# Two attention stages: the last copies of each item move from VectorE to ScalarE, and TensorE issues the next scores ahead of the transposes

## The chip, the cores and the metric

The kernel runs on one core of one Trainium2 chip. The metric is the device time of one execution in microseconds (us). Engines are named as in the profile: PE is TensorE (PEld its weight loads), DVE is VectorE, ACT is ScalarE, POOL is GpSimd, SP is SyncE.

## The reference

Two transformer blocks follow one another on 1024 latent tokens and 256 context tokens, all in float32. Most of the reference (an mLSTM branch, a mixture of experts with 16 experts, Fourier, convolution and pooling branches) isn't touched. The change lies in two attentions:

```python
# first block: 8 heads, queries are the 1024 latent tokens, keys all 1280 tokens
y_mla_l = attend(q_l, jnp.concatenate([k_c, k_l], 1), jnp.concatenate([v_c, v_l], 1))
...
# second block, two layers: 4 heads of 64
def one_block(qi):
    sc = jnp.einsum('bqkgd,bskd->bkgqs', qi, k_all, preferred_element_type=jnp.float32)
    p = jax.nn.softmax(sc, axis=-1).astype(v_all.dtype)
    return jnp.einsum('bkgqs,bskd->bqkgd', p, v_all)
```

The first layer of the second block also computes the attention of the 256 context tokens over themselves (`_context_attention`); the second layer doesn't.

## The kernel before

The program is a row of stages, each with its own buffers and semaphores, and a barrier of all engines between two of them. Three stages are instances of the two functions of the change: `attention` (tag `att`, first block) and `attention_2` (tags `at0` and `at1`, the two layers of the second block; the profile shows both as `at_`).

**Items.** Both split the work into items. An item is one head and 128 queries. `att` has 64 items (8 heads of 8). `at0` has 40 (4 heads, each 8 latent items against 1280 keys and then 2 context items against 256 keys), `at1` 32 latent items. For one item against 1280 keys:

- PE computes the scores of 128 queries by 1280 keys into three PSUM banks of `sc` (`scores`; `sc` has two such sets). In `att` that is 5 matmuls for each of the three banks (512, 512 and 256 columns), in `attention_2` 2 for each.
- DVE takes the row maximum and makes the bias of it (`maximum`, L1301 and L1304; L3178 and L3181).
- ACT computes the exponential of the whole row into `p` in SBUF and its sum (`exp`, L1251 and L3133). `p` has two buffers.
- DVE takes the reciprocal of the sum, and in `att` multiplies `p` by it (`normalise`, L1310 and L1312; it counts `p_ready`). `attention_2` scales the output instead.
- PE transposes `p` in ten blocks of 128 (`turn`), in three groups of 4, 4 and 2 blocks (`GROUPS`; a context item has one group of 2). Each group goes to one of the two PSUM banks of `tb`, alternately. ACT copies the first two groups to `pT` (`copy_turned`, L1276 and L3149), DVE the last one (`copy_last`, L1349 and L3194).
- PE multiplies `pT` by the values (`output`, 20 matmul records), one item late: the output of item n-1 is put into the same bank as the last group of item n, behind its two transposes. DVE copies it out together with that group (`copy_output`, L1340 and L3187).

`full[b]` counts the fillings of bank b of `tb`, `free[b]` its releases. So the third group of an item waits until the first group of the same item has been copied, the second group until the last group of the item before (and the output behind it) has been copied, and the first group until the second group of the item before has been.

**Order on PE before.** In `att`, for item t: wait for `p_ready`, first group, scores of item t+2, second group, third group with the output of item t-1 (L1216 to L1224). `attention_2` has the same order (`scores(n + 2)` ahead of the group `min(1, len(gs) - 1)`, so for a context item ahead of its only group). The last two items of `att` and of `attention_2` have no scores to issue.

**Order on ACT before.** For item t: the exponential of item t+1, then the copies of the first and second group of item t. As ACT doesn't copy the last group, its exponential waits for a semaphore of its own, `p_turned`, which PE counts at the last transpose of item t-1, ahead of the output matmuls.

**Order on DVE before.** For item t: maximum of item t+1, `normalise` (or the reciprocal) of item t, copy of the last group and of the output of item t-1.

**Heads.** In `att` the projections of a head (queries, keys, values) run through the same two banks `tb`. The last two items of a head (t = 6 and 7) are transposed only behind the projections of the next one (`LAG = 2`, `steps`). Ahead of the scores of a new head, PE waits for the copies of its last two value groups and for `qp_ready`, the last product of the projection on DVE. In `attention_2` ACT and DVE split the keys of heads 2 and 3 in two parts at `KEYS_1` (`split_high` L3143, `split_low` L3170) when item `2 * per_head - 2` begins; the scores of the first item of head 2 wait for that.

Of the kernel before, what the change touches and what calls it, by code (L numbers as in the profile page):

```python
# [11 lines left out]
ALU = mybir.AluOpType  # L12
ACT = mybir.ActivationFunctionType
# [1007 lines left out]
def attention(nc, g):  # L1021
# [7 lines left out]
    with Phase(nc, "att") as ph:  # L1029
# [22 lines left out]
        inv_ready, p_ready = ph.sem("inv_ready"), ph.sem("p_ready")  # L1052
        p_turned = ph.sem("p_turned")
        cs_in, y_out, y_gated = ph.sem("cs_in"), ph.sem("y_out"), ph.sem("y_gated")
# [42 lines left out]
        with nc.Block() as block:  # L1097
# [42 lines left out]
            def _(pe):  # L1140
# [45 lines left out]
                def turn(head, t, c, more=None):  # L1186
                    def make(b):
                        t0, tn = GROUPS[c]
                        for k in range(tn):
                            mm = pe.transpose(tb[:, b, k * P:(k + 1) * P],  # L1190
                                              p[:, t % 2, (t0 + k) * P:(t0 + k + 1) * P], g.ident[:])
                        if more:
                            mm.then_inc(p_turned, 1)
                            mm = more(b)
                        return mm
                    b, earlier = turn_use(head, t, c)
                    wait_count(pe, free[b], earlier)
                    make(b).then_inc(full[b], 1)
# [11 lines left out]
                def one(head, j, first):  # L1210
                    project(head, j)
                    if first:
                        for t in range(LAG):
                            scores(head, t, j)
                    for h, t in steps(head, first):
                        pe.wait_ge(p_ready, h * LT + t + 1)  # L1216
                        turn(h, t, 0)
                        scores(head, (t + LAG) % LT, j)
                        turn(h, t, 1)
                        if first and t == 0:  # L1220
                            turn(h, t, 2)
                        else:

                            pj = j if h is head and t > 0 else 1 - j  # L1224
                            turn(h, t, 2, output(before(h, t)[1], pj))
# [13 lines left out]
            def _(act):  # L1239
# [4 lines left out]
                def exp(head, t):  # L1244
                    act.wait_ge(bias_ready, head * LT + t + 1)
                    if isinstance(head, int) and head == 0 and t == 2:
                        b, earlier = turn_use(0, 0, TURN - 1)
                        act.wait_ge(full[b], earlier + 1)
                    else:
                        wait_count(act, p_turned, head * LT + t - 2)  # L1250
                    act.activation(p[:, t % 2, :], sc[:, t % 2].rearrange("p b n -> p (b n)")[:, 0:N_ALL], ACT.Exp,  # L1251
# [19 lines left out]

                def copy_turned(head, t, c):
                    t0, tn = GROUPS[c]
                    b, earlier = turn_use(head, t, c)
                    act.wait_ge(full[b], earlier + 1)
                    act.activation(pT[:, t % 2, t0:t0 + tn, :].rearrange("p t d -> p (t d)"),  # L1276
                                   tb[:, b, 0:tn * P], ACT.Copy).then_inc(free[b], 1)

                def one(head, j, first):
# [3 lines left out]
                    for h, t in steps(head, first):  # L1283
                        exp(*after(h, t))
                        copy_turned(h, t, 0)
                        copy_turned(h, t, 1)

                over_heads(act, one)
                last = HEADS - 1
                for t in range(LT - LAG, LT):  # L1290
                    if t + 1 < LT:
                        exp(last, t + 1)
                    for c in range(TURN - 1):
                        copy_turned(last, t, c)

            @block.vector
            def _(dve):
# [40 lines left out]

                def copy_output(b, head, t):
                    return dve.tensor_copy(g.yT[:, ds(head, 1), t * P:(t + 1) * P].rearrange("p o n -> p (o n)"),  # L1340
                                           tb[:, b, 2 * P:3 * P])

                def copy_last(head, t, first=False):
                    t0, tn = GROUPS[TURN - 1]
                    b, earlier = turn_use(head, t, TURN - 1)
                    dve.wait_ge(full[b], earlier + 1)
                    if not (first and t == 0):
                        copy_output(b, *before(head, t)).then_inc(y_out, 1)
                    dve.tensor_copy(pT[:, t % 2, t0:t0 + tn, :].rearrange("p t d -> p (t d)"), tb[:, b, 0:tn * P]).then_inc(free[b], 1)  # L1349

                def one(head, j, first):
# [3 lines left out]
                    for h, t in steps(head, first):  # L1355
                        maximum(*after(h, t))
                        normalise(h, t)
                        if t != LT - LAG and not (first and t == 0):
                            copy_last(*before(h, t), first)
                    copy_last(head, LT - LAG - 1, first)  # L1360

                over_heads(dve, one)
                last = HEADS - 1
                for t in range(LT - LAG, LT):
                    if t + 1 < LT:
                        maximum(last, t + 1)
                    normalise(last, t)
                    if t > LT - LAG:
                        copy_last(last, t - 1)
                copy_last(last, LT - 1)  # L1370
                b, earlier = use(last, USES + LAG * TURN)
                dve.wait_ge(full[b], earlier + 1)
                copy_output(b, last, LT - 1).then_inc(y_out, 1)


# [1587 lines left out]
def attention_2(nc, g, l, last, prefetch):  # L2963
# [5 lines left out]
    with Phase(nc, f"at{l}") as ph:  # L2969
# [13 lines left out]
        names = ("scored", "maxed", "bias_ready", "exped", "inv_ready", "raw_in", "high", "low", "y_done",  # L2983
                 "cleared", "y_turned", "pool_high", "pool_low", "first_in", "p_turned")
        scored, maxed, bias_ready, exped, inv_ready, raw_in, high, low, y_done, cleared, y_turned, pool_high, pool_low, first_in, p_turned = (
            ph.sem(n) for n in names)
# [42 lines left out]
        with nc.Block() as block:  # L3029
# [31 lines left out]
            def _(pe):  # L3061
                def turn(n, srcs, more=None):
# [5 lines left out]
                    if more is not None:  # L3068
                        mm.then_inc(p_turned, 1)
                        mm = output(b, more)  # L3070
# [26 lines left out]
                scores(1)  # L3097
                for n, (h, q0, keys) in enumerate(items):
                    pe.wait_ge(exped, n + 1)
                    gs = groups(keys)  # L3100
                    for c, (t0, tn) in enumerate(gs):

                        if c == min(1, len(gs) - 1) and n + 2 < len(items):
                            scores(n + 2)
                        more = n - 1 if c == len(gs) - 1 and n else None
# [18 lines left out]
            def _(act):  # L3124
                def exp(n):
                    h, q0, keys = items[n]
                    act.wait_ge(bias_ready, n + 1)
                    if n == 2:
                        m = first_use[1] - 1
                        act.wait_ge(full[m % 2], m // 2 + 1)  # L3130
                    if n > 2:
                        act.wait_ge(p_turned, n - 2)
                    act.activation(p[:, n % 2, 0:keys], sc[:, n % 2].rearrange("p b n -> p (b n)")[:, 0:keys], ACT.Exp,  # L3133
# [12 lines left out]

                def copy_turned(m, dst, w):
                    act.wait_ge(full[m % 2], m // 2 + 1)
                    act.activation(dst, tb[:, m % 2, 0:w], ACT.Copy).then_inc(free[m % 2], 1)  # L3149

# [5 lines left out]
                for n in range(len(items)):  # L3156
                    if n in splits_at:
                        split_high(splits_at[n])
                    if n + 1 < len(items):
                        exp(n + 1)  # L3160
                    for c, (t0, tn) in enumerate(groups(items[n][2])[:-1]):
                        copy_turned(first_use[n] + c, pT[:, n % 2, t0:t0 + tn, :].rearrange("p t d -> p (t d)"), tn * P)

            @block.vector
            def _(dve):
# [17 lines left out]

                def copy_output(b, n):
                    h, q0, _ = items[n]
                    dve.wait_ge(inv_ready, n + 1)
                    return dve.tensor_scalar(y[h // 2][:, q0 // P, half(h)], tb[:, b, 2 * P:2 * P + HD], inv[:, n % 4:n % 4 + 1],  # L3187
                                             None, ALU.mult)

                def copy_last(n):  # L3190
                    t0, tn = groups(items[n][2])[-1]
                    m = first_use[n + 1] - 1
                    dve.wait_ge(full[m % 2], m // 2 + 1)
                    ins = dve.tensor_copy(pT[:, n % 2, t0:t0 + tn, :].rearrange("p t d -> p (t d)"), tb[:, m % 2, 0:tn * P])  # L3194
                    if n:
                        ins = copy_output(m % 2, n - 1)
                    ins.then_inc(free[m % 2], 1)

                split_low(KEYS_0)
                split_low(QUERIES_0)  # L3200
                maximum(0)
                for n, (h, q0, keys) in enumerate(items):
# [5 lines left out]
                    dve.reciprocal(inv[:, n % 4:n % 4 + 1], total[:, n % 4:n % 4 + 1]).then_inc(inv_ready, 1)  # L3208
                    if n:
                        copy_last(n - 1)  # L3210
                copy_last(len(items) - 1)
                end = first_use[-1]
                dve.wait_ge(full[end % 2], end // 2 + 1)
                copy_output(end % 2, len(items) - 1).then_inc(y_done, 1)
                for n, (t, c0, cn) in enumerate(ends):
# [460 lines left out]
```

## Time and profile before

| | |
|---|---|
| median of 3 runs | 3709.26 us |
| lowest and highest | 3706.31 and 3710.91 us |
| profiled execution: time and span | 3706.31 us, 3704.5 us |
| PE busy | 3318.3 us (90%), 17029 matmuls |
| DVE busy | 1888.2 us (51%) |
| ACT busy | 1409.6 us (38%) |
| POOL busy | 680.0 us (18%) |
| HBM | 123 GB/s over the span |
| items of `att`, from the first scores | about 652 to 1241 us of the span |
| `at0` | about 2728 to 2911 us |
| `at1` | about 3399 to 3568 us |

The profiled execution is one of the three runs, and the fastest of them. Times of rows are microseconds from the start of its span. Busy time of PE is modelled from pipelined matmuls: a matmul's duration overlaps the next one's, so what a matmul costs is read from start to start.

### The profile page before, as it was taken

Reading aid. Unit: us, or ns where it says so; the run is one execution under the profiler, and the core shown is the slowest. Engines: PE = TensorE matmul, PEld = TensorE weight load, DVE = VectorE, ACT = ScalarE, POOL = GpSimd, SP = SyncE. Lnnn points to the kernel's source line nnn. Section 1 sums busy time; section 2 is a strip of 40 time slices with the busy share of each in tenths; the row PEclk is TensorE's granted clock in tenths of the full one; section 3 lists DMA queues with packets and bytes.
Section 4 is the critical chain, followed back from the end, with each engine's and each line's share of the span. In section 5 each row is a group of like instructions: output and inputs, shape, how many; then the busy total and the mean of one; then the engine's idle time right before and its main releaser. Section 6 shows DMA issues by size and latency. Waiting matters only on the chain. (4 is left out here: it accounts for less than half of the span.)

```text
span 3704.5 us, 42919 instructions
## 1 busy us (share of the span) xinstructions
PE 3318.3 (90%) x17029; PEld 2697.5 (73%) x17029; DVE 1888.2 (51%) x2598; ACT 1409.6 (38%) x1928; POOL 680.0 (18%) x446
## 2 busy tenths in 40 slices
PE   6989998999999699794999999599989894998989
PEld 3767775778778577573787787488878684886967
DVE  3356775444444354646888887514325433252543
ACT  4222232333333244432777776421135304112530
POOL 2100001021112244201555545300000003000000
PEclk8999999999999899896999999699999997999999
DMA  5426554110010131325999997411130023112102
GB/s 185 117 91 199 165 177 163 32 42 25 25 32 18 57 111 56 126 102 223 368 388 381 379 389 254 148 50 37 32 107 15 24 91 108 53 46 79 46 23 80
DMA packets 247537, 467.30 MB, mean 126 GB/s; under 512 B 25327, under 2 KB 136944, under 8 KB 247340
## 3 DMA queue, kind: packets, MB, share of 16 engines
q1 hardware_dynamic: 232904, 410.88, 32.2%
q0 software_dynamic: 14112, 53.51, 4.4%
q8 instruction: 140, 2.29, 0.3%
q14 instruction: 57, 0.47, 0.0%
q10 hardware_dynamic: 324, 0.15, 0.0%
HBM read 406.12 MB, written 51.03 MB: 123 GB/s over the span
## 5 line engine op out<-in xcount | busy, mean ns | idle before, releaser
L2378 DVE TENSOR_TENSOR exp_wl<-wts_raw,exp_wh 128x2048 fp32r<-128x2048 f32 x144 | 394.1, 2771 | 106.1 <-ACT exp_wh L2338 106.1
L2338 ACT ACTIVATE exp_wh<-wts_raw 128x2048 fp32r<-128x2048 f32 x192 | 368.1, 1919 | 196.1 <-PE exp_gate L2267 64.2
L2680 PE MATMUL pr_ps<-l_h_high,pr_wh 128*128 128x512 f32 (+1 forms) x896 | 336.0, 375 | 20.2 <-DVE pr_wl L2819 20.2
L2681 PE MATMUL pr_ps<-l_h_low,pr_wh 128*128 128x512 f32 (+1 forms) x896 | 330.7, 369 | 0.0
L2682 PE MATMUL pr_ps<-l_h_high,pr_wl 128*128 128x512 f32 (+1 forms) x896 | 329.8, 368 | 0.0
L726 PE MATMUL in_ps<-iw_h_high,in_wh 128*128 128x512 f32 (+1 forms) x696 | 274.8, 395 | 13.9 <-DVE in_wl L904 13.9
L2236 POOL TENSOR_TENSOR exp_wl<-wts_raw,exp_wh 128x2048 fp32r<-128x2048 f32 x48 | 229.1, 4774 | 265.2 <-ACT exp_wh L2338 265.2
L727 PE MATMUL in_ps<-iw_h_low,in_wh 128*128 128x512 f32 (+1 forms) x696 | 264.5, 380 | 0.0
L728 PE MATMUL in_ps<-iw_h_high,in_wl 128*128 128x512 f32 (+1 forms) x696 | 264.0, 379 | 0.0
L2819 DVE TENSOR_TENSOR pr_wl<-pw_raw,pr_wh 128x512 fp32r<-128x512 f32 x88 | 60.1, 691 | 358.3 <-ACT pr_wh L2741 357.0
L2680 PEld LDWEIGHTS pr_ps<-l_h_high,pr_wh 128*128 128x128 f32 x896 | 170.4, 190 | 51.8 <-DVE pr_wl L2819 20.9
L2681 PEld LDWEIGHTS pr_ps<-l_h_low,pr_wh 128*128 128x128 f32 x896 | 170.3, 190 | 30.4 <-issue 2.4
L2682 PEld LDWEIGHTS pr_ps<-l_h_high,pr_wl 128*128 128x128 f32 x896 | 170.1, 190 | 28.4
L1301 DVE TENSOR_REDUCE att_st<-att_sc 128x1 f32<-128x1280 f32 x64 | 95.5, 1491 | 165.7 <-PE att_sc L142 165.5
L726 PEld LDWEIGHTS in_ps<-iw_h_high,in_wh 128*128 128x128 f32 x696 | 133.1, 191 | 50.3 <-DVE in_wl L904 14.3
L2741 ACT ACTIVATE pr_wh<-pw_raw 128x512 fp32r<-128x512 f32 x88 | 54.9, 630 | 275.5 <-PE pr_ps L2682 268.9
L142 PE MATMUL at_tb<-at_v,at_pT 128*128 128x64 f32 x1312 | 157.0, 275 | 1.4 <-DVE at_y L3187 1.4
L142 PEld LDWEIGHTS at_tb<-at_v,at_pT 128*128 128x128 f32 x1312 | 154.6, 194 | 1.7 <-DVE at_y L3187 1.7
L142 PE MATMUL att_tb<-att_pT,att_v 128*128 128x128 f32 x1280 | 154.1, 276 | 0.8 <-DVE att_pT L1349 0.8
L727 PEld LDWEIGHTS in_ps<-iw_h_low,in_wh 128*128 128x128 f32 x696 | 132.9, 191 | 28.8 <-issue 5.1
L728 PEld LDWEIGHTS in_ps<-iw_h_high,in_wl 128*128 128x128 f32 x696 | 132.6, 191 | 25.2
L1276 ACT ACTIVATE att_pT<-att_tb 128x512 f32<-128x512 f32 x128 | 76.5, 598 | 192.6 <-PE att_tb L1190 192.6
(514 smaller groups left out, 7485.3 us busy)
## 6 DMA issues: line engine op xcount, KB each, us to landing
wts_raw<-in_w_e_gate SPq DMA_DIRECT2D x64, 1024.0 KB, 9.6
wts_raw<-in_w_e_up SPq DMA_DIRECT2D x64, 1024.0 KB, 9.1
wts_raw<-in_w_e_down SPq DMA_DIRECT2D x64, 1024.0 KB, 7.6
in_mw<-in_w_mod SPq DMA_DIRECT2D x80, 512.0 KB, 4.4
pw_raw<-in_w_in SPq DMA_DIRECT2D x88, 256.0 KB, 2.9
iw_raw<-in_w_in SPq DMA_DIRECT2D x74, 256.0 KB, 4.7
mod_w<-in_w_mod SPq DMA_DIRECT2D x4, 2048.0 KB, 12.0
wo_w<-in_w_out SPq DMA_DIRECT2D x2, 4096.0 KB, 21.2
```

Of the source, the lines that this page charges most:

```text
L142: mm = nc.tensor.matmul(out, lhsT, rhs, start=n == 0, stop=n == last)
L726: nc.tensor.matmul(out, wh[:, slot, k, :], hi, start=h == 0 and k == 0, stop=False)
L727: nc.tensor.matmul(out, wh[:, slot, k, :], lw, start=False, stop=False)
L728: mm = nc.tensor.matmul(out, wl[:, slot, k, :], hi, start=False, stop=h == 1 and k == KH - 1)
L1276: act.activation(pT[:, t % 2, t0:t0 + tn, :].rearrange("p t d -> p (t d)"), tb[:, b, 0:tn * P], ACT.Copy).then_inc(free[b], 1)
L1301: dve.tensor_reduce(st[:, t % 2, 0:1], sc[:, t % 2].rearrange("p b n -> p (b n)")[:, 0:N_ALL], AX.X, ALU.max).then_inc(maxed, 1)
L2236: pool.tensor_tensor(wl[:, POOL_SLOT], raw[:, m % RAW_RING], wh[:, POOL_SLOT].bitcast(F32), ALU.subtract).then_inc(low_pool, 1)
L2338: act.activation(wh[:, m % RING], raw[:, m % RAW_RING], ACT.Copy).then_inc(high, 1)
L2378: dve.tensor_tensor(wl[:, m % RING], raw[:, m % RAW_RING], wh[:, m % RING].bitcast(F32), ALU.subtract).then_inc(low, 1)
L2680: nc.tensor.matmul(out, wh[:, slot, k, :], hi, start=h == 0 and k == 0, stop=False)
L2681: nc.tensor.matmul(out, wh[:, slot, k, :], lw, start=False, stop=False)
L2682: mm = nc.tensor.matmul(out, wl[:, slot, k, :], hi, start=False, stop=h == 1 and k == KH - 1)
```

## The change

It has four parts, the same in both functions:

1. The copies that DVE did for the last group and the output (`copy_last`, `copy_output`) are done by ACT, as a third `copy_turned` of each item. In `att` ACT copies the output first and then the last group, in `attention_2` the group first and then the output, with the reciprocal as the `scale` of the activation.
2. The semaphore `p_turned` and the waits on it in `exp` are gone: ACT's exponential of item t+1 stands behind ACT's own copy of the last group of item t-1.
3. PE issues the scores of item t+2 first, ahead of the wait for `p_ready` (or `exped`) and of all three groups of item t, where they stood between the first and the second group.
4. At the end of each stage ACT copies the last output.

```diff
@@ att, PE @@
                     for h, t in steps(head, first):
+                        scores(head, (t + LAG) % LT, j)
                         pe.wait_ge(p_ready, h * LT + t + 1)
                         turn(h, t, 0)
-                        scores(head, (t + LAG) % LT, j)
                         turn(h, t, 1)
@@ att, ACT @@
                 def exp(head, t):
                     act.wait_ge(bias_ready, head * LT + t + 1)
-                    if isinstance(head, int) and head == 0 and t == 2:
-                        b, earlier = turn_use(0, 0, TURN - 1)
-                        act.wait_ge(full[b], earlier + 1)
-                    else:
-                        wait_count(act, p_turned, head * LT + t - 2)
...
-                def copy_turned(head, t, c):
+                def copy_turned(head, t, c, output_of=None):
                     t0, tn = GROUPS[c]
                     b, earlier = turn_use(head, t, c)
                     act.wait_ge(full[b], earlier + 1)
+                    if output_of:
+                        copy_output(b, *output_of).then_inc(y_out, 1)
                     act.activation(pT[:, t % 2, t0:t0 + tn, :].rearrange("p t d -> p (t d)"),
                                    tb[:, b, 0:tn * P], ACT.Copy).then_inc(free[b], 1)
+
+                def copy_output(b, head, t):
+                    return act.activation(g.yT[:, ds(head, 1), t * P:(t + 1) * P].rearrange("p o n -> p (o n)"),
+                                          tb[:, b, 2 * P:3 * P], ACT.Copy)
...
                         exp(*after(h, t))
                         copy_turned(h, t, 0)
                         copy_turned(h, t, 1)
+                        copy_turned(h, t, 2, None if first and t == 0 else before(h, t))
@@ att, DVE @@
                         maximum(*after(h, t))
                         normalise(h, t)
-                        if t != LT - LAG and not (first and t == 0):
-                            copy_last(*before(h, t), first)
-                    copy_last(head, LT - LAG - 1, first)
@@ attention_2, PE @@
                 for n, (h, q0, keys) in enumerate(items):
+                    if n + 2 < len(items):
+                        scores(n + 2)
                     pe.wait_ge(exped, n + 1)
                     gs = groups(keys)
                     for c, (t0, tn) in enumerate(gs):
-                        if c == min(1, len(gs) - 1) and n + 2 < len(items):
-                            scores(n + 2)
@@ attention_2, ACT @@
                     act.wait_ge(bias_ready, n + 1)
-                    if n == 2:
-                        m = first_use[1] - 1
-                        act.wait_ge(full[m % 2], m // 2 + 1)
-                    if n > 2:
-                        act.wait_ge(p_turned, n - 2)
...
+                def copy_output(b, n):
+                    h, q0, _ = items[n]
+                    act.wait_ge(inv_ready, n + 1)
+                    return act.activation(y[h // 2][:, q0 // P, half(h)], tb[:, b, 2 * P:2 * P + HD], ACT.Copy,
+                                          scale=inv[:, n % 4:n % 4 + 1])
+
-                def copy_turned(m, dst, w):
+                def copy_turned(m, dst, w, output_of=None):
                     act.wait_ge(full[m % 2], m // 2 + 1)
-                    act.activation(dst, tb[:, m % 2, 0:w], ACT.Copy).then_inc(free[m % 2], 1)
+                    ins = act.activation(dst, tb[:, m % 2, 0:w], ACT.Copy)
+                    if output_of is not None:
+                        ins = copy_output(m % 2, output_of)
+                    ins.then_inc(free[m % 2], 1)
@@ attention_2, DVE @@
                     dve.wait_ge(exped, n + 1)
                     dve.reciprocal(inv[:, n % 4:n % 4 + 1], total[:, n % 4:n % 4 + 1]).then_inc(inv_ready, 1)
-                    if n:
-                        copy_last(n - 1)
-                copy_last(len(items) - 1)
```

No matmul, no element and no transfer is added or removed. For each item one or two copies change their engine, and the order of each engine's program changes as shown.

## Rows read from the trace of the kernel before

**Rows 1.** Busy time by stretch: length, then each engine, clock, DMA share, GB/s.

```profile
1100.00:1130.00 30.00, 29.71 (x208) 27.17 (x209) 13.75 (x26) 12.41 (x20) 9.64 (x4) 1.00 0.21 71
2788.00:2815.00 27.00, 26.94 (x222) 25.58 (x221) 13.89 (x32) 16.85 (x27) 0.00 (x0) 1.00 0.01 1
3475.00:3480.00 5.00, 3.31 (x22) 2.49 (x21) 4.72 (x7) 1.80 (x4) 0.00 (x0) 1.00 0.45 91
3480.00:3485.00 5.00, 4.45 (x27) 4.48 (x27) 1.18 (x5) 2.40 (x4) 3.39 (x2) 0.66 0.07 14
```

**Rows 2.** Timeline of PE, one item of att: start us, duration us, instruction.

```profile
880.13 0.66 PE L1190 MATMUL att_tb<-g_ident,att_p 128*128 128x128 f32 x4
880.54 0.47 PE L142 MATMUL att_sc<-att_kh,att_qh 128*128 128x512 f32 x1
...
883.53 0.82 PE L1190 MATMUL att_tb<-g_ident,att_p 128*128 128x128 f32 x6
884.18 2.40 PE L142 MATMUL att_tb<-att_pT,att_v 128*128 128x128 f32 x20
886.53 0.65 PE L1190 MATMUL att_tb<-g_ident,att_p 128*128 128x128 f32 x4
```

**Rows 3.** Timeline of DVE behind that item's output.

```profile
886.73 0.29 DVE L1340 COPY g_yT<-att_tb 128x128 f32 x1 [0.33 <-PE att_tb L142]
```

**Rows 4.** Timeline of PE and ACT, last items of att (no scores left).

```profile
1222.90 2.40 PE L142 MATMUL att_tb<-att_pT,att_v 128*128 128x128 f32 x20
1228.69 2.42 PE L1190 MATMUL att_tb<-g_ident,att_p 128*128 128x128 f32 x10 [3.40 <-DVE att_p L1312]
...
1233.77 0.60 PE L1190 MATMUL att_tb<-g_ident,att_p 128*128 128x128 f32 x4
...
1235.36 2.40 PE L142 MATMUL att_tb<-att_pT,att_v 128*128 128x128 f32 x20
...
1234.41 0.60 ACT L1276 ACTIVATE att_pT<-att_tb 128x512 f32<-128x512 f32 x1 [3.18 <-PE att_tb L1190]
```

**Rows 5.** Timeline of DVE: the last copy of att.

```profile
1241.07 0.29 DVE L1340 COPY g_yT<-att_tb 128x128 f32<-128x128 f32 x1 [2.65 <-PE att_tb L142]
```

**Rows 6.** Timeline of ACT and PE, start of att: first exponential, first output.

```profile
657.46 1.33 ACT L1251 ACTIVATE att_p<-att_sc,att_st 128x1280 f32<-128x1280 f32 x1 [3.66 <-DVE att_st L1304]
...
673.30 2.40 PE L142 MATMUL att_tb<-att_pT,att_v 128*128 128x128 f32 x20
```

**Rows 7.** Timeline of PE and ACT behind a head's projections in att.

```profile
873.83 0.65 PE L1190 MATMUL att_tb<-g_ident,att_p 128*128 128x128 f32 x4 [0.78 <-DVE att_p L1312]
...
873.08 0.38 ACT L1242 ACTIVATE att_v<-att_tb 128x256 f32<-128x256 f32 x1 [0.30 <-PE att_tb L142]
873.36 1.32 ACT L1251 ACTIVATE att_p<-att_sc,att_st 128x1280 f32<-128x1280 f32 x1
```

**Rows 8.** Timeline of PE in at0: three outputs in a row.

```profile
2764.27 2.34 PE L142 MATMUL at_tb<-at_v,at_pT 128*128 128x64 f32 x20
...
2768.71 2.34 PE L142 MATMUL at_tb<-at_v,at_pT 128*128 128x64 f32 x20
...
2772.52 2.34 PE L142 MATMUL at_tb<-at_v,at_pT 128*128 128x64 f32 x20
```

**Rows 9.** Timeline of DVE in at0, behind the second of those outputs.

```profile
2771.09 0.42 DVE L3194 COPY at_pT<-at_tb 128x256 f32<-128x256 f32 x1 [1.02 <-PE at_tb L142]
```

**Rows 10.** Timeline of ACT and PE in at0, first latent item of head 1.

```profile
2785.33 1.42 ACT L3133 ACTIVATE at_p<-at_sc,at_st,l_rq 128x1280 f32<-128x1280 f32 x1 [2.10 <-DVE at_st L3181]
...
2786.74 1.07 ACT L3149 ACTIVATE at_pT<-at_tb 128x512 f32<-128x512 f32 x2
...
2787.71 0.56 PE L142 MATMUL at_tb<-at_v,at_pT 128*128 128x64 f32 x4
```

**Rows 11.** Timeline of PE and ACT in at1 where the keys are split.

```profile
3473.47 2.34 PE L142 MATMUL at_tb<-at_v,at_pT 128*128 128x64 f32 x20
...
3473.95 1.26 ACT L3143 ACTIVATE at_kh<-at_raw 128x1280 fp32r<-128x1280 f32 x1
```

More of the change, by code:

```diff
@@ L1052, in attention @@
         inv_ready, p_ready = ph.sem("inv_ready"), ph.sem("p_ready")
-        p_turned = ph.sem("p_turned")
         cs_in, y_out, y_gated = ph.sem("cs_in"), ph.sem("y_out"), ph.sem("y_gated")
@@ L1191, in make @@
                                               p[:, t % 2, (t0 + k) * P:(t0 + k + 1) * P], g.ident[:])
[L1192 to L1195, printed above, removed]
+                        return more(b) if more else mm
                     b, earlier = turn_use(head, t, c)
@@ L1292, in _ @@
                         exp(last, t + 1)
-                    for c in range(TURN - 1):
-                        copy_turned(last, t, c)
+                    for c in range(TURN):
+                        copy_turned(last, t, c, (last, t - 1) if c == TURN - 1 else None)
+                b, earlier = use(last, USES + LAG * TURN)
+                act.wait_ge(full[b], earlier + 1)
+                copy_output(b, last, LT - 1).then_inc(y_out, 1)
             @block.vector
@@ L1337, in split @@
                                       ALU.subtract).then_inc(qp_ready, 1)
[L1339 to L1349, printed above, removed]
                 def one(head, j, first):
@@ L1367, in _ @@
                     normalise(last, t)
[L1368 to L1373, printed above, removed]
 def natural(u):
@@ L2983, in attention_2 @@
         names = ("scored", "maxed", "bias_ready", "exped", "inv_ready", "raw_in", "high", "low", "y_done",
-                 "cleared", "y_turned", "pool_high", "pool_low", "first_in", "p_turned")
-        scored, maxed, bias_ready, exped, inv_ready, raw_in, high, low, y_done, cleared, y_turned, pool_high, pool_low, first_in, p_turned = (
+                 "cleared", "y_turned", "pool_high", "pool_low", "first_in")
+        scored, maxed, bias_ready, exped, inv_ready, raw_in, high, low, y_done, cleared, y_turned, pool_high, pool_low, first_in = (
             ph.sem(n) for n in names)
@@ L3068, in turn @@
                     if more is not None:
-                        mm.then_inc(p_turned, 1)
                         mm = output(b, more)
@@ L3160, in _ @@
                         exp(n + 1)
-                    for c, (t0, tn) in enumerate(groups(items[n][2])[:-1]):
-                        copy_turned(first_use[n] + c, pT[:, n % 2, t0:t0 + tn, :].rearrange("p t d -> p (t d)"), tn * P)
+                    gs = groups(items[n][2])
+                    for c, (t0, tn) in enumerate(gs):
+                        copy_turned(first_use[n] + c, pT[:, n % 2, t0:t0 + tn, :].rearrange("p t d -> p (t d)"), tn * P,
+                                    n - 1 if c == len(gs) - 1 and n else None)
+                end = first_use[-1]
+                act.wait_ge(full[end % 2], end // 2 + 1)
+                copy_output(end % 2, len(items) - 1).then_inc(y_done, 1)
             @block.vector
@@ L3182, in maximum @@
                                       ALU.mult, ALU.mult).then_inc(bias_ready, 1)
[L3184 to L3194, printed above, removed]
-                    if n:
-                        ins = copy_output(m % 2, n - 1)
-                    ins.then_inc(free[m % 2], 1)
                 split_low(KEYS_0)
@@ L3208, in _ @@
                     dve.reciprocal(inv[:, n % 4:n % 4 + 1], total[:, n % 4:n % 4 + 1]).then_inc(inv_ready, 1)
-                    if n:
-                        copy_last(n - 1)
-                copy_last(len(items) - 1)
-                end = first_use[-1]
-                dve.wait_ge(full[end % 2], end // 2 + 1)
-                copy_output(end % 2, len(items) - 1).then_inc(y_done, 1)
                 for n, (t, c0, cn) in enumerate(ends):
```

## The prediction

> **What bounds the kernel now.** I read the page first (PE is busy for 90% of the span, DVE for 51%), then the busy time by stretch inside the three stages, then the timelines of PE, ACT and DVE over single items. In a steady stretch of `att` PE is busy for 29.71 of 30 us, in `at0` for 26.94 of 27, both at a granted clock of 1.00, which is the 2.4 GHz level; DVE and ACT are busy for 41% to 62% [rows 1]. So in the steady part PE sets the time, and nothing that DVE or ACT is relieved of can shorten it. The reader is to see in the timeline that one item of `att` goes without a gap from first group to first group, 880.13 to 886.53, 6.40 us (another item takes 6.30, 873.83 to 880.13 [rows 2, 7]; I use 6.35). It is made of the first group 0.41, the scores 2.99, the six other transposes 0.65, and the output with the next start 2.3. In `at0` output follows output after 4.44 us, and after 3.81 us where the scores issued are those of a short context item [rows 8]. PE waits only at edges: 3.40 us ahead of the last items of `att` [rows 4], at the start, and behind projections, 0.78 us in the case shown [rows 7].
>
> **What the order of before hides.** The third group of an item needs the bank of the first group, so it waits for ACT's copy of that one. Before, the scores of 2.99 us lie between them and hide it. Where there are none, the cost is in the trace already: in the last item of `att` the first group starts at 1233.77, its copy on ACT at 1234.41 (+0.64) and takes 0.60, and the output starts at 1235.36, which is 0.95 behind the start of that copy, 1.59 behind the first group [rows 4]. With nothing to wait for, the ten transposes take 0.41 + 0.65 = 1.06 us [rows 2]. The change makes this the rule: the scores now stand ahead of all three groups. They hide the copy of the last group, which ACT finishes some 0.5 us after the output's end; the copy of the first group has lost its cover. **Cost of part 3: 1.59 - 1.06 = 0.53 us** for an item of `att`; I take 0.50, as the hand-overs scatter by some hundredths. Bounds: 0.40 (copy start and release each a few hundredths quicker) and 0.60.
>
> **Is ACT in time for it in att?** An output is ready for copying 886.73 - 884.18 = 2.55 us behind its start [rows 2, 3]. ACT then has two short copies and the exponential of the next item but one. A 256-wide copy on ACT takes the place of 0.28 us (873.08 to 873.36 [rows 7]); the 128-wide one has no row on ACT. Its bounds are nothing and 0.28; I take 0.15 for `att`, since its duration should lie below the 0.38 of the 256-wide copy by some 0.1. The exponential blocks ACT for 1.32 us (1.33 with its overlap [rows 6]). So ACT is free at 2.55 + 0.43 + 1.32 = 4.3, and the first group's copy is due at 2.3 + 2.99 + 0.64 = 5.9. There are 1.6 us to spare; the waits that part 2 takes away and puts behind copies cost nothing here.
>
> **Edges of att.** *Start:* PE waits for DVE, which puts the maximum of item 1 and the product of item 0 ahead of the transposes. Now it issues the scores of item 2 as soon as the first exponential is done, at 657.46 + 1.4 = 658.9. From there 2.99 + 0.64 + 0.95, twice, gives a first output at 668.1 instead of 673.30 [rows 6]: **-5.2**. *Behind the projections of the 7 later heads:* the scores start at the release of the last value copy, 873.46 + 0.07, rather than at 873.83; from there to the output 2.99 + 1.59 = 4.58 instead of 0.41 + 2.99 + 0.65 = 4.05, so +0.2 for such an item, 7 of them **+1.5**. *End:* DVE held the maximum of the last item behind a copy that waited for an output, hence the 3.40 us [rows 4]. That is gone. From the output at 1222.90: exponential and copies let the next output start at 2.55 + 0.43 + 1.32 + 0.95 = 5.25 us, the one after it at 2.55 + 0.43 + 0.95 = 3.93, and from there two copies (3.1), the last output matmuls (2.5) and its copy (0.3) are 5.9: 15.1 us against 1241.07 + 0.29 - 1222.90 = 18.5 [rows 4, 5]: **-3.4**. *Steady items:* 64 less 2 at the start, 7 and 2 at the end is 53, times 0.50: **+26.5**. Stage `att`: **+19.4**.
>
> **attention_2: here ACT's chain closes.** The scores are short there. From the start of an output: the last group and the output can be copied after 2771.09 - 2768.71 = 2.38 us [rows 8, 9]; then come the two short copies; then the exponential, behind which the next copy starts 1.41 later (2785.33 to 2786.74); then that copy's third group and the next output, 2787.71 - 2786.74 = 0.97 behind its start [rows 10]. The two copies: 0.28 for the group, and for the 64-wide output with a `scale` read from memory I take 0.22: about 0.1 less than 0.28 by width, and 0.09 more for the pointer, which is by how much the exponential of `att` (constant scale, 1.33 [rows 6]) is quicker than this one (1.42 [rows 10]). Together 0.50. Bounds: 0.28, where the second costs nothing, and 0.75. The sum is 2.38 + 0.50 + 1.41 + 0.97 = 5.26 us from output to output, against 4.44: **+0.82**. The path over PE alone is the item of before with the ten transposes (1.06 [rows 2]) replaced by their exposed form: 4.44 - 1.06 + 0.64 + 0.97 = 4.99. So the chain over ACT is the longer, and with the low bound (5.04) the two are level, at +0.6 and +0.55.
>
> A price from a page: the Trainium skill, ScalarE: Activation LUTs, section What ACT_TABLE_LOAD costs, gives 186 ns + 0.833 ns for each element, about 93 ns more for a pointer operand and about 93 ns of overlap; that is 0.31 + 0.24 = 0.55 us for the two copies, and would add 0.05 us for each of 55 items, 2.8 us to the sum. The trace agrees on the pointer (0.09 us).
>
> Counting: +0.82 for items with full scores both before and behind, 4 of head 0 and 5 of each other head in `at0`, 27 in `at1`, 46 items: **+37.7**. Items whose scores are those of a context item, or that have none but still an exponential behind them: 5 items, 5.26 - 3.81 = 1.45 each, **+7.2**. The last latent item of each head in `at0` has an exponential of 256 columns in its chain. By the two lengths of copies, 0.60 for 512 and 0.38 for 256 columns [rows 4, 7], 1024 columns less are 0.87 less, so 0.54 instead of 1.41: 4.39 - 3.81 = 0.58, 4 times, **+2.3**. First item of a head behind context items: its exponential waits for its maximum, as before, 0; the context items themselves, 0, as their scores already stood ahead of their group and hide the copies. **Key split:** ACT began it 0.48 us behind an output's start (3473.47 to 3473.95 [rows 11]); now it stands behind the copies, at 2.38 + 0.50 = 2.88. The scores of head 2 wait for it, and in `at1` the first group now waits behind these scores: +2.4 us in each layer, **+4.8**. Starts and ends of both layers: within 0.2 of before. Both layers: **+52**.
>
> **Sum:** 19.4 + 52.0 = +71.4. The work taken from DVE is worth nothing, it lies beside PE. DMA queues, SP and POOL don't move; POOL's gate of a head waits for the output copies but has a head's time. The profiled execution took 3706.3; so 3777.7. The median of the runs shown lies 2.9 above that execution, which gives 3780.6.
>
> **Rivals.**
>
> *A. Only the first group's copy is exposed (ACT is in time in attention_2 as well).* Speaks for it that the two small copies have no row on ACT; against it that even at 0.28 the chain is level. Then 46 items cost 0.55, the 9 others 0.2 less: 3781 - 14 = 3767. Chance 0.12.
>
> *B. The clock falls.* After a stretch in which PE was busy for 3.31 of 5 us, the clock granted in the next 5 us was 0.66, a mix of the 1.2 and 2.4 GHz levels [rows 1]. The change leaves a gap of some 0.8 us in each 5.26 us, so PE is busy for 84%, which is more than those 66%. If it ran at a mean of 0.66 all through `attention_2`, 4.44 us of work would take 6.7, +1.5 more for each of 55 items: 3863. Chance 0.07. The Trainium skill, TensorE: Matmul & The Clock Gate, section A second HAM failure mode: psum-queue depth-cycling, tells of small idle times between groups of matmuls, from cycling through PSUM banks, that made the clock swing between its levels; by that rule the time would be this rival's. The trace bears on it only by the row named, where the gap was longer.
>
> *C. The edges outweigh (faster).* PE may lose nothing inside an item, if the copy of the first group is released while the second group's transposes still run. Then only the edges count: -5.2, -3.4, and 7 times 0.3, with +4.8 for the keys: 3709 - 6 = 3703. It decides below 0.1 us for each of the 108 items with exposed transposes. Against it stands the 1.59 against 1.06 of the row, which is this very sequence. Chance 0.06.
>
> *D. The change moves nothing* (loss and gain at the edges cancel, or another engine was waited for all along): 3709, chance 0.04. PE at 29.71 of 30 us speaks against it.
>
> **How the numbers follow.** Forecast 0.71. Its own range: ACT's two copies (-12 to +14), 0.40 to 0.60 in `att` (-5 to +5), a slow stretch behind each key split (up to +4): 3763 to 3801. The range given takes in rival A and something of unnamed small terms: 3748 to 3806. A measurement of this kernel can tell about 0.2%, 7.4 us, from no change. Faster 0.06 (C, whose value lies close to that bound, with what is unnamed), same 0.05 (D), slower 0.89 (forecast, A, B).
>
> **What would show it.** In the changed kernel: in `att` 1.59 us from first group to output, PE idle some 0.5 us ahead of the third group with ACT's L1276 copy as releaser, items of 6.85; the wait of 3.40 us at the end gone, the first output some 5 us earlier. In `at0` and `at1` 5.26 from output to output, ACT without idle time between the output copy and the first group's copy. I am wrong if the third group doesn't wait, if ACT's small copies take over 0.75 or under 0.28, or if the clock in these stages drops below 0.9.

## The result: 1.7% slower

The changed kernel takes 3771.06 us (median of 4 runs, 3766.44 to 3771.94), the kernel before 3708.7 us on the same chip. The ratio is 1.0168, 95% interval 1.0153 to 1.0181. The forecast was 3781, range 3748 to 3806.

The profiled execution took 3770.24 us, 63.9 more than that of before. The three stages hold nearly all of it (63.5 us). Read from the output matmuls of the timelines, in the profiled executions:

| stage | before, us | after, us | difference | forecast |
|---|---|---|---|---|
| `att`, first scores to last copy | 652.55 to 1241.36 | 651.94 to 1252.47 | +11.7 | +19.4 |
| `at0`, first to last output | 154.48 | 180.83 | +26.3 | +26 |
| `at1`, first to last output | 141.11 | 166.63 | +25.5 | +26 |
| sum | | | +63.5 | +71.4 |

First the busy time by stretch after the change (columns as in [rows 1]): steady parts of `att` and of `at0`, a part of `at0` with context items, and the end of `at1`.

```profile
1100.00:1130.00 30.00, 28.36 (x189) 23.92 (x188) 15.61 (x22) 12.63 (x25) 0.00 (x0) 1.00 0.08 23
2811.00:2830.00 19.00, 17.30 (x135) 15.97 (x134) 5.53 (x10) 10.32 (x21) 0.00 (x0) 1.00 0.00 1
2785.00:2800.00 15.00, 13.63 (x101) 12.82 (x100) 2.44 (x9) 6.45 (x17) 4.14 (x2) 0.89 0.06 13
3612.00:3624.00 12.00, 10.01 (x60) 9.22 (x58) 0.16 (x1) 4.31 (x10) 0.00 (x0) 0.72 0.00 1
```

PE no longer fills the stretch in `at0`: 17.30 of 19 us, against 26.94 of 27 [rows 1]. The granted clock stayed at 1.00 in the steady parts; in the last two rows it was lower.

Next the waits of PE over `att` (who waited for whom: us in total, times, longest), the first line before the change and the other two after it:

```profile
PE att_tb L1190 <- DVE att_p L1312: 15.4, 11, 3.4
PE att_tb L1189 <- ACT att_pT L1269: 17.2, 65, 1.1
PE att_sc L142 <- ACT att_v L1238: 4.3, 8, 0.6
```

Before, the transposes waited 15.4 us in 11 places for DVE's `att_p`; now they wait 65 times for ACT's copy, about once an item. One item of `att` in the timelines of PE and ACT:

```profile
882.83 1.03 PE L1189 MATMUL att_tb<-g_ident,att_p 128*128 128x128 f32 x8
884.12 0.44 PE L1189 MATMUL att_tb<-g_ident,att_p 128*128 128x128 f32 x2 [0.25 <-ACT att_pT L1269]
884.39 2.40 PE L142 MATMUL att_tb<-att_pT,att_v 128*128 128x128 f32 x20
886.54 0.48 PE L142 MATMUL att_sc<-att_kh,att_qh 128*128 128x512 f32 x1
...
889.52 1.04 PE L1189 MATMUL att_tb<-g_ident,att_p 128*128 128x128 f32 x8
...
891.08 2.40 PE L142 MATMUL att_tb<-att_pT,att_v 128*128 128x128 f32 x20
```

```profile
883.47 1.08 ACT L1269 ACTIVATE att_pT<-att_tb 128x512 f32<-128x512 f32 x2 [1.40 <-PE att_tb L1189]
886.92 0.28 ACT L1273 ACTIVATE g_yT<-att_tb 128x128 f32 x1 [2.36 <-PE att_tb L142]
887.09 0.38 ACT L1269 ACTIVATE att_pT<-att_tb 128x256 f32<-128x256 f32 x1
887.35 1.33 ACT L1242 ACTIVATE att_p<-att_sc,att_st 128x1280 f32<-128x1280 f32 x1
```

The first group starts at 882.83, its copy at 883.47 (+0.64), the third group waits for it until 884.12, the output starts at 884.39: 1.56 us from first group to output, where [rows 4] had 1.59. The profile calls only 0.25 us of it idle, since the modelled ends of the transposes cover the rest; read from start to start the wait is 0.5 us (1.56 against the 1.06 of [rows 2]). ACT is idle for 1.40 us ahead of the copy, so in `att` it had time. An item, from output to output, takes 884.39 to 891.08, which is 6.69 us; the mean of the 53 steady ones is 6.70.

In `at0`, two outputs in the timeline of PE, and ACT between them:

```profile
2774.19 0.41 PE L3047 MATMUL at_tb<-g_ident,at_p 128*128 128x128 f32 x2 [0.57 <-ACT at_pT L3129]
2774.44 2.34 PE L142 MATMUL at_tb<-at_v,at_pT 128*128 128x64 f32 x20
...
2779.68 2.34 PE L142 MATMUL at_tb<-at_v,at_pT 128*128 128x64 f32 x20
```

```profile
2776.82 0.38 ACT L3129 ACTIVATE at_pT<-at_tb 128x256 f32<-128x256 f32 x1 [2.28 <-PE at_tb L142]
2777.10 0.31 ACT L3124 ACTIVATE l_parts<-at_tb,at_inv 128x64 f32<-128x64 f32 x1
2777.29 1.42 ACT L3107 ACTIVATE at_p<-at_sc,at_st,l_rq 128x1280 f32<-128x1280 f32 x1
2778.59 0.21 ACT L3107 ACTIVATION_READ_ACCUMULATOR at_p<-at_sc,at_st,l_rq 128x1 f32 x1
2778.69 1.09 ACT L3129 ACTIVATE at_pT<-at_tb 128x512 f32<-128x512 f32 x2
```

This is the chain of the prediction, link by link: output to copy 2.38 (2774.44 to 2776.82), two copies 0.28 + 0.19 = 0.47 (0.50 was taken), the exponential 1.40, and 0.99 from the copy of the first group to the next output. Sum 5.24. ACT waits for the output to end (2.28 us); from there to the copy of the first group it has no idle time, and PE waits for that copy.

### The profile page after: what moved, and what is told of

Its sections match the earlier page's. It is cut to its first block and busy times, and to the rows that moved or that the text cites. A ratio compares the mean times of both kernels' runs of the same rounds, so it can differ in the third digit from the quotient of the medians.

```text
span 3768.5 us, 42746 instructions
## 1 busy us (share of the span) xinstructions
PE 3343.0 (89%) x17029; PEld 2700.8 (72%) x17029; DVE 1806.8 (48%) x2326; ACT 1456.8 (39%) x2200; POOL 679.4 (18%) x446
## 5 line engine op out<-in xcount | busy, mean ns | idle before, releaser
L3166 DVE TENSOR_REDUCE at_st<-at_sc 128x1 f32<-128x1280 f32 (+1 forms) x72 | 98.8, 1372 | 199.6 <-PE at_sc L142 199.6
L3129 ACT ACTIVATE at_pT<-at_tb 128x512 f32<-128x512 f32 (+1 forms) x200 | 97.5, 526 | 152.0 <-PE at_tb L142 150.7
```

What stands on the lines that cost most here:

```text
L3129: ins = act.activation(dst, tb[:, m % 2, 0:w], ACT.Copy)
L3166: dve.tensor_reduce(st[:, n % 2, 0:1], sc[:, n % 2].rearrange("p b n -> p (b n)")[:, 0:keys], AX.X, ALU.max).then_inc(maxed, 1)
```

## The experiments

Times are medians; the ratio is to the kernel before on the same chip, with its 95% interval. "Item" is the mean distance in us from output to output in the steady stretches of the profiled execution.

| kernel | us | ratio | item of `att` | item of `at0`, `at1` |
|---|---|---|---|---|
| before | 3708.7 to 3710.8 | | 6.35 | 4.44 |
| changed | 3771.06 | 1.0168 (1.0153 to 1.0181) | 6.70 | 5.25 |
| order_only | 3745.68 | 1.0094 (1.0077 to 1.0111) | 6.70 | 5.02 |
| copies_only | 3762.55 | 1.0136 (1.0119 to 1.0153) | 6.34 | 5.25 |
| exp_first | 3750.32 | 1.0109 (1.0092 to 1.0126) | 6.70 | 5.02 |
| groups_343 | 3763.21 | 1.0137 (1.012 to 1.0153) | 6.59 | 5.25 |
| norm_first | 3691.82 | 0.9955 (0.9942 to 0.9969) | 6.21 | 4.44 |
| combined | 3686.62 | 0.9938 (0.9924 to 0.9951) | 6.21 | 4.44 |

### order_only: part 3 alone

```diff
 # the kernel before, att and attention_2 alike
+                        scores(head, (t + LAG) % LT, j)
                         pe.wait_ge(p_ready, h * LT + t + 1)
                         turn(h, t, 0)
-                        scores(head, (t + LAG) % LT, j)
```

> Part 3 alone, in both functions: PE issues the scores first, but DVE still copies the last group and the output, and ACT's exponential still waits for p_turned. Theory (two separate costs: the exposed copy of the first group, and ACT's chain): att items take 6.71 us as in the changed kernel, the 3.40 us wait at the end of att stays, attention_2 items take 4.99 us (the path over PE alone), so about 3752 us. Rival (the exposed copy is all there is, and ACT's chain is only what fills that wait): attention_2 items take 5.25 us here as well, about 3766 us.

Measured: items 6.70 and 5.02, the wait of 3.40 us at the end of `att` kept. The median of 3745.68 is 6 us below the 3752 expected. The item behind the key split of `at1` accounts for part of it: it took 7.66 us before, in a stretch at a low clock, and 5.02 here. Timelines of PE and ACT in `at0`:

```profile
2778.91 1.03 PE L3067 MATMUL at_tb<-g_ident,at_p 128*128 128x128 f32 x8
2780.28 0.41 PE L3067 MATMUL at_tb<-g_ident,at_p 128*128 128x128 f32 x2 [0.34 <-ACT at_pT L3149]
2780.53 2.34 PE L142 MATMUL at_tb<-at_v,at_pT 128*128 128x64 f32 x20
```

```profile
2779.54 1.08 ACT L3149 ACTIVATE at_pT<-at_tb 128x512 f32<-128x512 f32 x2 [2.18 <-PE at_tb L3067]
```

ACT was idle for 2.18 us ahead of the copy; PE waits 0.34 all the same. So the exposed copy costs by itself, and in `attention_2` ACT's chain costs another 0.23 us (5.25 against 5.02).

### copies_only: parts 1, 2 and 4 alone

```diff
 # the changed kernel, att and attention_2 alike
-                        scores(head, (t + LAG) % LT, j)
                         pe.wait_ge(p_ready, h * LT + t + 1)
                         turn(h, t, 0)
+                        scores(head, (t + LAG) % LT, j)
```

> Parts 1, 2 and 4 alone: ACT makes all copies and has no p_turned, but PE keeps the order of before (scores between first and second group). Theory (ACT's chain closes by itself in attention_2, and ACT has time to spare in att): att items stay at 6.35 us, the end of att is 3.5 us shorter, attention_2 items take 5.25 us, so about 3755 us. Rival (the exposed first group is the cost and ACT is in time wherever scores cover its copy): attention_2 items stay at 4.44, about 3705 us.

Measured: `att` items 6.34, `attention_2` items 5.25. PE in `at0`, with the scores back between first and second group:

```profile
2773.15 0.60 PE L3047 MATMUL at_tb<-g_ident,at_p 128*128 128x128 f32 x4
2774.36 0.41 PE L3047 MATMUL at_tb<-g_ident,at_p 128*128 128x128 f32 x2 [0.62 <-ACT at_pT L3129]
2774.61 2.34 PE L142 MATMUL at_tb<-at_v,at_pT 128*128 128x64 f32 x20
```

The third group still waits, though scores of 1.24 us lie ahead of the second: ACT reaches the copy late. The two costs are not additive: each order alone gives its own bound (5.02 over PE, 5.25 over ACT), and the changed kernel takes the larger. The median is 8 us above what was expected, and what makes these 8 us isn't shown: the only profile is of its slowest run, 3773.1 us. In that execution `at0` is 10 us longer than in the changed kernel, which lies in the stretch around the context items of the first head:

```profile
2764.00:2775.00 11.00, 9.77 (x78) 9.00 (x78) 4.02 (x8) 6.14 (x13) 0.00 (x0) 1.00 0.65 209
2775.00:2785.00 10.00, 8.67 (x60) 8.22 (x60) 1.43 (x7) 4.59 (x11) 0.37 (x1) 0.80 0.01 2
2785.00:2795.00 10.00, 10.00 (x45) 9.61 (x44) 2.01 (x5) 1.73 (x5) 3.77 (x2) 0.50 0.33 66
```

PE was granted 0.50, the 1.2 GHz level, all through the third stretch. In the stretch before it had waited for ACT, and was busy for 8.67 of 10 us.

### exp_first: ACT's exponential out of the chain

```diff
 # the changed kernel, attention_2, ACT; p_turned is back
                     if n + 1 < len(items):
                         exp(n + 1)
+                    if n:
+                        copy_last(n - 1)
...
-                    gs = groups(items[n][2])
-                    for c, (t0, tn) in enumerate(gs):
+                    for c, (t0, tn) in enumerate(groups(items[n][2])[:-1]):
```

> The changed kernel, but in attention_2 ACT does the exponential of item n+1 ahead of its copy of the last group of item n-1, with p_turned as in the kernel before. Theory (the exponential in the chain is what makes 5.25 out of 4.99): items of at0 and at1 take 4.99 us, those with short or no scores about 4.1 instead of 5.25, about 3751 us. Rival (the two small copies on ACT themselves, or their hand-over, are the cost): items stay near 5.25, about 3771 us.

Measured: 5.02, and 4.10 where the scores are those of a context item. ACT makes the same copies as in the changed kernel; only the order differs. So it was the exponential queued behind those copies, and not the copies, that turned 5.02 into 5.25.

### groups_343: a shorter first group

```diff
 # the changed kernel, att
-        GROUPS = [(0, 4), (4, 4), (8, 2)]
+        GROUPS = [(0, 3), (3, 4), (7, 3)]
```

The output goes to the fourth quarter of its bank instead of the third, and the values of the projections are copied in the same groups.

> The changed kernel with the ten transposes of att in groups of 3, 4 and 3 instead of 4, 4 and 2 (values of the projections in the same groups). Theory (the third group waits for ACT's copy of the first): the first group ends 0.11 us earlier, its copy is 0.11 shorter, the third group has 0.11 more behind it, so 1.56 from first group to output becomes 1.46, items 6.70 become 6.60, about 3765 us. Rival (the gap is a fixed hand-over or a wait for another engine): 1.56 plus 0.11 or unchanged, 3771 us or more.

Measured: 6.59 against 6.70, as expected of a wait for a copy whose size shrank. A fixed hand-over would have left 6.70. First group to output, from its timeline of PE: 887.78 to 889.24, 1.46 us. The median, 3763.21, is near the expected 3765, but its profiled execution, again the slowest run (3770.58), had a long stretch at a clock of 0.50 in `at0`, where its code is that of the changed kernel.

```profile
887.78 1.61 PE L1189 MATMUL att_tb<-g_ident,att_p 128*128 128x128 f32 x10
889.24 2.40 PE L142 MATMUL att_tb<-att_pT,att_v 128*128 128x128 f32 x20
```

### norm_first: what was hidden in the item of before

```diff
 # the kernel before, att, DVE
-                        maximum(*after(h, t))
                         normalise(h, t)
+                        maximum(*after(h, t))
```

> The kernel before, with one swap on DVE in att: normalise of item t ahead of the maximum of item t+1. The change cost 0.36 us per item of att and not 0.50; the missing 0.14 lies between an output and what follows it (2.30 before, 2.16 after). Theory W: before, the first group waited for p_ready, because DVE's maximum stood ahead of normalise, and the profile shows no idle time for it, as the modelled end of the output covers it. Then items go from 6.35 to 6.21 us, the waits behind the projections (about 1 us each, 7 of them) go, the end gets some 1.5 shorter: about 3691 us. Rival O (an output takes 0.14 longer when transposes follow than when scores follow): items stay at 6.35, only the edges gain, about 3699 us.

Measured: items 6.21, 3691.82 us, as theory W has it. The edges came out otherwise than expected: a head's projections are 0.6 us shorter in place of 1, and the end isn't shorter at all, its wait of 3.40 us is kept; the start, for which nothing was named, is 4.5 us shorter. The timelines of PE and DVE:

```profile
872.13 2.40 PE L142 MATMUL att_tb<-att_pT,att_v 128*128 128x128 f32 x20
874.36 0.60 PE L1190 MATMUL att_tb<-g_ident,att_p 128*128 128x128 f32 x4
```

```profile
869.18 0.89 DVE L1312 TENSOR_SCALAR att_p<-att_p,att_st 128x1280 f32<-128x1280 f32 x1
```

The transposes' operand was ready at 870.07, 4.3 us before they start. The item takes 6.21 us: output 2.23, first group 0.36, and scores and other transposes as before. Before it was 2.30 and 0.41. So W holds for the 0.14 of the item, 0.07 ahead of the first group and 0.05 inside it. What theory O says is seen too, in another place: with scores behind it an output took 2.15 us in the changed kernel, 0.08 less than the 2.23 here. The changed item pays 0.54 us more from first group to output (1.56 against 0.36 + 0.66) and gets these 0.08 back. In the kernel before, the DVE row that released the first group of [rows 2] ended at 879.19 + 0.89 = 880.08, and the group started at 880.13:

```profile
879.19 0.89 DVE L1312 TENSOR_SCALAR att_p<-att_p,att_st 128x1280 f32<-128x1280 f32 x1
```

### combined: the copies on ACT, the order of before on PE, the swap on DVE

```diff
 # copies_only in att, attention_2 as before; DVE as in norm_first; PE in att:
+                        ahead = first and t < LAG
+                        if ahead:
+                            scores(head, t + LAG, j)
                         pe.wait_ge(p_ready, h * LT + t + 1)
                         turn(h, t, 0)
-                        scores(head, (t + LAG) % LT, j)
+                        if not ahead:
+                            scores(head, (t + LAG) % LT, j)
```

> att: copies on ACT (parts 1, 2 and 4), PE's order of before except that items 0 and 1 of the first head issue their scores first, and on DVE normalise ahead of the maximum. attention_2 as in the kernel before. Theory W: items 6.21 us (-7), start -5.3, behind projections -7 in all, end -3.5: about 3686 us, faster than both. Rival O: items 6.35, about 3693 us. If moving the copies to ACT had a cost in att of its own: 3700 us or more.

Measured: 3686.62 us, 0.6% faster than before and 2.2% faster than the changed kernel. So moving the copies to ACT does no harm in `att` where the scores cover them. Its interval overlaps that of norm_first, 5 us above it: most of the gain is the swap on DVE.

## Why the prediction was right, and which term was mis-sized

- **The exposed copy of the first group** (0.53 us from 1.59 - 1.06, taken as 0.50 an item): the mechanism is shown by order_only and groups_343, and it measured 1.56 from first group to output. Against an item with no wait in it, 6.21 (norm_first), the changed one of 6.70 costs 0.49. But the item of before was 6.35, and "items of 6.85" became 6.70. The step that failed is the one that made up the 6.35: **"the output with the next start 2.3" was taken for matmul work** that would stay. It held a wait of the first group for `p_ready`, which DVE gave only after a maximum; the part of 0.14 us is shown by norm_first. Part 3 removes that wait too, as PE now has the scores to do, so the net is 0.35 against the 0.50 taken. 53 items times 0.15 is 8 us, about the difference between +19.4 and +11.7. With it falls the reading that PE alone sets the time of the steady part: taking copies from DVE doesn't shorten the item (6.34 in copies_only), but an earlier product on DVE does.
- **ACT in time in att:** shown, 1.40 us idle ahead of the copy, 1.6 forecast.
- **Edges of att:** start 652.55 to 673.30 before, 651.94 to 667.36 after, -5.3 (forecast -5.2). End 1252.47 - 1237.55 = 14.9 against 18.5, -3.5 (forecast -3.4). Projections: outputs across them were 29.57 to 29.67 apart in five of seven cases, now 29.87 to 29.93, +0.3 each (forecast +0.2). The other two went from 31.87 to 31.70 and from 31.56 to 33.81, the second with a clock of 0.83 at its start (first row below) where it had been 1.00. The steady items cost +17.1 in all: 52 of them 0.35 each, while one got 1.3 shorter, since it had taken 8.04 before, where a DVE product took 2.59 us in place of 0.89 (last row below). Against the forecast these two are +2.0 and -1.7 us, and nearly cancel.
- **ACT's chain in attention_2:** 5.25 measured, 5.26 forecast; the path over PE 5.02 (order_only, exp_first), 4.99 forecast. Items in front of the short exponential: 4.40, forecast 4.39, but 5.44 in the first head, in the stretch where the clock was 0.89.
- **Key split:** in `at0` the item took 8.43 against 5.97, +2.46 (forecast +2.4), and the next one 3.71 against 4.18. In `at1` the item went from 7.33 to 10.09, +2.8, but the one behind it from 7.66 to 5.25. The stretch at a low clock of [rows 1] had held this second item; after the change it came earlier, inside the first (second row below: 0.66 again). The two items together gained +0.3, where the forecast had +2.4 and +0.8.

```profile
1080.00:1090.00 10.00, 8.06 (x31) 4.63 (x30) 0.00 (x0) 1.32 (x4) 0.00 (x0) 0.83 0.02 3
3525.00:3530.00 5.00, 4.19 (x18) 3.63 (x18) 3.91 (x7) 2.60 (x4) 0.00 (x0) 0.66 0.53 108
3615.00:3620.00 5.00, 5.00 (x25) 4.56 (x25) 0.00 (x0) 1.52 (x4) 0.00 (x0) 0.50 0.01 3
```

```profile
748.43 2.59 DVE L1312 TENSOR_SCALAR att_p<-att_p,att_st 128x1280 f32<-128x1280 f32 x1
```

- **Rival A** (ACT in time): refuted by copies_only. **C** and **D**: refuted by the result. **B** (the clock falls) did not come about in the steady items, with PE busy for 91%. But at two places of `attention_2` it did, and with it the prediction's own sign of being wrong, a clock below 0.9: 0.89 and 0.72 in the rows of the result. The last output but one of `at1` came 6.08 us after the one ahead of it. No exponential stands in its chain, so the forecast for it was the 3.81 of before within 0.2; the clock there was 0.50 (3615 to 3620, above). The last output came 3.57 after it, against 3.05. These two cost +2.8, about what the key split of `at1` cost less than forecast: that `at1` came out at +25.5 for +26 is in part luck. In copies_only and groups_343 the stretch at 0.50 made `at0` 190.5 and 190.8 us long instead of 180.8. What brings it on in one program and not in another is open, and whether it also spreads the runs of copies_only (3758.83 to 3773.1) isn't shown, as only one run of each was profiled.

The Trainium skill, TensorE: Matmul & The Clock Gate, section A second HAM failure mode: psum-queue depth-cycling, tells of a kernel that cycled through PSUM banks, in which frequent small idle times between groups of matmuls made the clock swing. The trace could agree only at the places named; the steady items of 5.25 us, with 0.57 us of shown idle time each, kept 1.00.

The estimate by the figures of the Trainium skill, ScalarE: Activation LUTs, section What ACT_TABLE_LOAD costs, was 0.55 us for the two copies. The rows show 0.47, with single durations of 0.38 and 0.31.

## What to carry to other kernels

Where two banks take turns, ask for each filling which independent work lies between the previous release of its bank and its own start; an order that looks earlier for one operand can take the cover from another. Ask of an in-order engine what stands behind the instruction that you give it: a copy of 0.3 us was cheap, the exponential queued behind it was not. And a busy engine in the profile can hide a wait in the modelled tail of its last matmul: compare start-to-start distances with those of a place where nothing is waited for.

## What the runs showed that was not expected

- A wait of up to 0.15 us per item for DVE left almost no idle time in the profile of the kernel before, in which PE read 29.71 of 30 us; removing it took the steady items from 6.35 to 6.21 us.
- The clock granted to PE around the context items of the first head differed from kernel to kernel on the same code: in the changed kernel 0.66 for 5 us and then 0.99, in groups_343 0.50 for 15 us. The difference is 10 us of time.
